# An eight-by-eight choice of the first experts, with steps moved around the match and the values of tiles 5 to 7 spread over later slots

## The diff under test

Five things. `choose` of the very first pair takes its first eight experts from the sums of the two best eights (64 candidates in `cand8`, with ranks of 3 bits) before the second eights are looked for; all other pairs keep their arithmetic. The matmul `rms_sum`, until now issued with `spread`, becomes a step of its own ahead of `copy_query`, and `spread` goes behind `copy_match`. Of the sixteen interleaved key steps of tiles 6 and 7 one goes behind `turn_query`, seven ahead of `copy_match` and eight behind `spread`; the key norm and turn of tile 5 go into the middle of the choice. Gathers 0 and 1 are issued at `choose` 1 and gathers 2 and 3 at `choose` 3. Last, tile 5's value steps lie in slots 0 to 2 (before: slot 0) and those of tiles 6 and 7 in slots 2 to 5 (before: 1 to 4). Cut out below: the declaration of `cand8`, and the entries of the new step in the tables.

```diff
 def query_steps(s, p):
     first = p == 0
-    steps = [("query", s, p, b) for b in range(QUERY_STEPS)] + [("copy_query", s, p)] + [("spread", s), ("norm2", s)] * first
-    steps += [("turn_query", s, p), ("copy_turned", s, p), ("match", s, p), ("copy_match", s, p)] + [("h2", s)] * first
+    steps = [("query", s, p, b) for b in range(QUERY_STEPS)] + [("rms_sum", s), ("norm2", s)] * first + [("copy_query", s, p)]
+    steps += [("turn_query", s, p), ("copy_turned", s, p), ("match", s, p), ("copy_match", s, p)] + [("spread", s), ("h2", s)] * first
     return steps + [("choose", s, p, i) for i in range(CHOOSE)]
...
                     put(("value_out", n))
                 else:
-                    later.extend([(at + 2, ("key_sums", n)), (at + 6, ("key_norm", n)), (at + 10, ("turn_k", n))])
+                    later.append((at + 2, ("key_sums", n)))
+                    if n == AHEAD[0]:
+                        later.extend([(at + 6, ("key_norm", n)), (at + 10, ("turn_k", n))])
     fill(KT)
     put(("turn_k", 3))
-    for step in attention_steps(0) + query_steps(0, 0):
+    last = [("key", n, k) for k in range(KT) for n in LATE[1:]]
+    chain, tail = attention_steps(0), query_steps(0, 0)
+    for step in chain + tail[:tail.index(("spread", 0))]:
         if step == ("copy_match", 0, 0):
-            steps += [("key", n, k) for k in range(KT) for n in LATE[1:]]
+            steps += last[1:KT]
         put(step)
         fill(ROOM.get(step[0], 0) + (step == ("scores", 0, 0)))
-    assert not ahead
-    return steps + [x[1] for x in later] + [("key_sums", LATE[1])]
+        if step == ("turn_query", 0, 0):
+            steps.append(last[0])
+    assert not ahead and not later
+    steps += [("spread", 0)] + last[KT:] + [("choose", 0, 0, 0), ("choose", 0, 0, 1), ("h2", 0)]
+    steps += [("choose", 0, 0, i) for i in (2, 3, 5)] + [("key_norm", AHEAD[1]), ("turn_k", AHEAD[1])]
+    return steps + [("choose", 0, 0, i) for i in (4, 6)] + [("key_sums", LATE[1])]
 PROLOGUE = prologue()
...
             at[first + i * (last - first) // len(steps)].append(step)
     first, *rest = [values_of(n) + [("value_out", n)] for n in LATE]
-    at[0] += first + [("key_norm", LATE[1]), ("key_sums", LATE[2])]
-    at[1] += [("key_norm", LATE[2]), ("turn_k", LATE[1])]
-    at[2] += [("turn_k", LATE[2])]
-    spread([x for steps in rest for x in steps], 1, 5)
+    at[0] += first[:4] + [("key_norm", LATE[1])]
+    at[1] += [("key_sums", LATE[2])] + first[4:6] + [("turn_k", LATE[1])]
+    at[2] += [("key_norm", LATE[2])] + first[6:] + [("turn_k", LATE[2])]
+    spread([x for steps in rest for x in steps], 2, 6)
     spread(query_steps(0, 1), 3, 9)
     for s in range(PIECES):
         for p in range(1, PAIRS):
...
     places = {"W": 2, "T": 2, "K": 1, "V": 1}
     special = {("key", 1): "V", ("value", 0): "W", ("value", 1): "W", ("key", AHEAD[0]): "V", ("value", AHEAD[0]): "K",
-               ("key", LATE[1]): "T", ("key", LATE[2]): "W", ("value", LATE[0]): "W"}
+               ("key", LATE[1]): "W", ("key", LATE[2]): "T", ("value", LATE[0]): "W"}
     kind = {"own": "T", "conv_in": "T", "q": "W", "turn_q": "T", "key": "K", "value": "V", "turn_k": "T", "ln_mean": "T",
             "ln_var": "T", "scores": "W", "turn_probs": "W", "outputs": "T", "combine": "T", "turn_a": "T",
             "w_out": "W", "spread": "W", "turn_h2": "T", "query": "T", "turn_query": "T", "match": "T", "rms_sum": "T"}
...
                 inverse_root(rms2_r[:, s:s + 1]).then_inc(rms2_root, 1)
             def choose(s, p, part):
-                if s == p == 0 and part == 3:
-                    for g in range(AT_ONCE):
+                if s == p == 0 and part in (1, 3):
+                    for g in range(AT_ONCE // 2 * (part == 3), AT_ONCE // 2 * (1 + (part == 3))):
                         gather(g)
             def next_gathers(x):
...
                 for n in range(HALVES):
                     last = pe.matmul(place("spread", s)[:, n * HALF:(n + 1) * HALF], spread2[:, n], scaled[:], start=True, stop=True)
                 last.then_inc(fills("spread", s), 1)
+            def rms_sum(s):
                 pe.wait_ge(rms2_squared, s + 1)
                 begin("rms_sum", s)
                 pe.matmul(place("rms_sum", s)[:, 0:1], ident_dup[:], rms2_part[:], start=True, stop=True).then_inc(fills("rms_sum", s), 1)
...
                 dve.wait_ge(rms2_asked, s + 1)
                 dve.sem_inc(drains("rms_sum", s), 1)
-            def pick_experts(i, some):
-                n = some.stop - some.start
-                grid = [P, n, TOPK]
-                dve.tensor_scalar(sel_ab[:, 0, some], sel_at[:, some], 4, None, ALU.logical_shift_right)
-                then(dve.tensor_scalar(sel_ab[:, 1, some], sel_at[:, some], TOPK - 1, None, ALU.bitwise_and))
+            def pick_experts(i, some, bits=4):
+                n, w = some.stop - some.start, 2 ** bits
+                grid = [P, n, w]
+                dve.tensor_scalar(sel_ab[:, 0, some], sel_at[:, some], bits, None, ALU.logical_shift_right)
+                then(dve.tensor_scalar(sel_ab[:, 1, some], sel_at[:, some], w - 1, None, ALU.bitwise_and))
                 then(dve.tensor_copy(rank_ab[:, :, some], sel_ab[:, :, some]))
                 for c in range(2):
-                    last = dve.tensor_tensor(pick[:, c, some], rank_ab[:, c, some].unsqueeze(2).broadcast_to(grid),
-                                             iota16[:].unsqueeze(1).broadcast_to(grid), ALU.is_equal)
+                    last = dve.tensor_tensor(pick[:, c, some, 0:w], rank_ab[:, c, some].unsqueeze(2).broadcast_to(grid),
+                                             iota16[:, 0:w].unsqueeze(1).broadcast_to(grid), ALU.is_equal)
                 then(last)
                 for c in range(2):
-                    last = dve.tensor_tensor(pick[:, c, some], pick[:, c, some], best_id[:, c].unsqueeze(1).broadcast_to(grid), ALU.mult)
+                    last = dve.tensor_tensor(pick[:, c, some, 0:w], pick[:, c, some, 0:w], best_id[:, c, 0:w].unsqueeze(1).broadcast_to(grid), ALU.mult)
                 then(last)
-                then(dve.tensor_reduce(chosen[:, :, some], pick[:, :, some], AX.X, ALU.add))
+                then(dve.tensor_reduce(chosen[:, :, some], pick[:, :, some, 0:w], AX.X, ALU.add))
                 dve.scalar_tensor_tensor(expert[:, i * TOPK + some.start:i * TOPK + some.stop], chosen[:, 0, some], float(N_KEYS), chosen[:, 1, some],
                                          ALU.mult, ALU.add).then_inc(expert_ready, 1)
...
                 i = s * PAIRS + p
                 slots = slice(i * TOPK, (i + 1) * TOPK)
-                if part in (0, 1):
-                    eight = slice(8 * part, 8 * part + 8)
-                    dve.wait_ge(*empty("match", s, p))
+                lists, grid = (slice(0, 8), slice(8, TOPK)), cand[:].rearrange("p (a b) -> p a b", a=TOPK)
+                def head(half):
                     for c in range(2):
-                        last = dve.max(best[:, c, eight], sub[:, c])
+                        last = dve.max(best[:, c, lists[half]], sub[:, c])
                     then(last)
                     for c in range(2):
-                        last = dve.max_index(best_at[:, c, eight], best[:, c, eight], sub[:, c])
+                        last = dve.max_index(best_at[:, c, lists[half]], best[:, c, lists[half]], sub[:, c])
                     then(last)
-                    if part == 0:
-                        for c in range(2):
-                            last = dve.match_replace(sub[:, c], best[:, c, eight], sub[:, c], TAKEN)
-                        then(last)
-                    return
+                def behead():
+                    for c in range(2):
+                        last = dve.match_replace(sub[:, c], best[:, c, lists[0]], sub[:, c], TAKEN)
+                    then(last)
+                def candidates():
+                    then(dve.tensor_copy(best_id[:], best_at[:]))
+                    then(dve.tensor_tensor(grid, best[:, 0].unsqueeze(2).broadcast_to([P, TOPK, TOPK]),
+                                           best[:, 1].unsqueeze(1).broadcast_to([P, TOPK, TOPK]), ALU.add))
+                def select(half, source):
+                    then(dve.max(sel[:, lists[half]], source[:]))
+                    then(dve.max_index(sel_at[:, lists[half]], sel[:, lists[half]], source[:]))
                 halves = i == 0
-                if part == 2:
-                    then(dve.tensor_copy(best_id[:], best_at[:]))
-                    then(dve.tensor_tensor(cand[:].rearrange("p (a b) -> p a b", a=TOPK), best[:, 0].unsqueeze(2).broadcast_to([P, TOPK, TOPK]),
-                                           best[:, 1].unsqueeze(1).broadcast_to([P, TOPK, TOPK]), ALU.add))
-                if part in (2, 3):
-                    eight = slice(8 * (part - 2), 8 * (part - 2) + 8)
-                    if halves and part == 3:
-                        pick_experts(i, slice(0, 8))
```

(39 more changed lines are left out.)

## The program it belongs to

```python
def peer(h, wq, keys, u_tab, v_tab):          # 16384 experts, 8 heads, 16 of them each
    q = (xc @ wq).reshape(PEER_CHUNK, PEER_HEADS, 2, PEER_QDIM // 2)
    sub = jnp.einsum("thcd,hcnd->thcn", q, keys)
    s_top, i_top = lax.top_k(sub, PEER_TOPK)               # 16 of 128, twice
    cand = s_top[:, :, 0, :, None] + s_top[:, :, 1, None, :]
    sel_s, sel_i = lax.top_k(cand.reshape(..., 256), PEER_TOPK)
    i1 = jnp.take_along_axis(i_top[:, :, 0], sel_i // PEER_TOPK, axis=-1)
    i2 = jnp.take_along_axis(i_top[:, :, 1], sel_i % PEER_TOPK, axis=-1)
    eid = i1 * N_KEYS + i2
    g = jax.nn.softmax(sel_s, axis=-1)
    act = gelu(einsum("thkd,td->thk", u_tab[eid], xc))
    return einsum("thk,thkd->td", g * act, v_tab[eid])
x = x + hybrid_mixer(rmsnorm(x, g1), ...)                  # keys and values of all 1024 tokens
x = x + peer(rmsnorm(x, g2), ...)
```

## Where the time went without the edit

| | before |
|---|---|
| median of 3 executions | 589.91 us (589.91 to 594.77) |
| the profiled execution's own time | 589.53 us |
| its span (core 0; cores 584.9 to 587.4) | 587.4 us |
| busy share of the span: TensorE, VectorE, ScalarE, GpSimd | 71%, 54%, 38%, 29% |
| gathers (software queue) | 134.23 MB, 67.7% of 16 engines' span |
| other loads and stores (hardware queue) | 38.17 MB, 19.7% |
| chain that ended last, largest parts | gathers 45%, sums of rows on TensorE (L865) 5%, dot products (L1331) 6% |
| one gather, issue to landing, median | 20.2 us |

### One profiled run, no edit

One profiled execution on the slowest core, in us unless ns is written; L12 is line 12 of the kernel. 1 busy time (PEld: TensorE's weight loads), 2 busy tenths in 40 slices (PEclk: granted clock), 3 DMA queues, 4 the chain that ended last, 5 costly groups with the idle time before them and its releaser, 6 DMA issues.

```text
span 587.4 us, 5569 instructions; the slowest of 8 cores (584.9 to 587.4 us)
## 1 busy us (share of the span) xinstructions
PE 417.0 (71%) x1722; PEld 191.5 (33%) x1726; DVE 316.0 (54%) x775; ACT 226.1 (38%) x572; POOL 169.0 (29%) x168
## 2 busy tenths in 40 slices
PE   2999988899896677686666557656565764546565
PEld 1897976646663132342122102110210210001100
DVE  3756963332741766924673483475458438543342
ACT  4641266321242275762253334324234333422222
POOL 3010122011335133324233434323433333333300
PEclk9999999999999698999789857675856868575556
DMA  7989744514499999999999999999999999999993
GB/s 225 332 268 330 256 158 152 189 54 144 141 316 325 343 342 331 331 342 316 341 344 339 340 339 330 335 335 335 346 340 326 337 339 343 340 341 335 337 331 115
DMA packets 27181, 172.75 MB, mean 294 GB/s; under 512 B 3984, under 2 KB 4112, under 8 KB 9104
## 3 DMA queue, kind: packets, MB, share of 16 engines
q0 software_dynamic: 18432, 134.23, 67.7%
q1 hardware_dynamic: 8720, 38.17, 19.7%
HBM read 171.86 MB, written 0.52 MB: 293 GB/s over the span
## 4 chain that ended last, share of the span: by engine, by line
DMA 47%; PE 23%; DVE 15%; ACT 8%; issue 5%; POOL 0%; SPq 0%; another core or an unknown queue 0%; DVEq 0%; POOLq 0%; ACTq 0%
DMA rows<-in_table,expert 45%; PE out_ps L742 7%; DVE rows L1331 6%; PE out_ps L865 5%; PE turn_ps L713 2%; PE wide_ps L742 2%; DMA w_kv<-in_w_kv 2%; PE wide_ps L802 2%; DVE conv L1137 1%; ACT act_out L1048 1%; PE wide_ps L721 1%; PE wide_ps L762 1%; ACT diag L1051 1%; ACT act_out L1046 1%; ACT L1046 1%
## 5 line engine op out<-in xcount | busy, mean ns | idle before, releaser
L865 PE MATMUL out_ps<-rows,diag 128*64 128x512 f32 x512 | 195.3, 856 | 142.5 <-ACT diag L1051 141.9
L1331 DVE CUSTOM_DVE_ANT_0 rows<-rows,h 128x1024 f32<-128x1024 f32 x128 | 156.2, 1225 | 153.8 <-DMA rows<-in_table,expert 151.0
L659 POOL DMA_INDIRECT rows<-in_table,expert x128 | 139.9, 1093 | 265.7 <-PE out_ps L865 239.0
L865 PEld LDWEIGHTS out_ps<-rows,diag 128*64 128x64 f32 x512 | 32.7, 171 | 270.8 <-ACT diag L1051 264.8
L1046 ACT ACTIVATE act_out<-act_in 128x1 f32<-128x1 f32 x128 | 25.9, 202 | 245.1 <-DVE act_in L1331 245.0
L1051 ACT ACTIVATE diag<-ident_dup,act_out 128x64 f32<-128x64 f32 x128 | 44.5, 348 | 4.2
L1048 ACT ACTIVATE act_out<-act_out,gate 128x1 f32<-128x1 f32 x128 | 37.7, 294 | 4.2
L664 POOL TENSOR_TENSOR group_r<-group_r,minus_half 128x8 f32<-128x8 f32 x11 | 19.1, 1738 | 53.1 <-DVE group_r L1177 53.0
L742 PE MATMUL out_ps<-w_hi,x_hi 128*128 128x512 f32 x56 | 23.8, 424 | 12.7 <-DVE w_kv_lo L1242 11.0
L742 PE MATMUL out_ps<-w_kv_lo,x_hi 128*128 128x512 f32 x56 | 22.8, 407 | 0.0
L742 PE MATMUL out_ps<-w_hi,x_t_lo 128*128 128x512 f32 x56 | 22.7, 405 | 0.0
(11 more groups left out here) (192 smaller groups left out, 557.2 us busy)
## 6 DMA issues: line engine op xcount, KB each, us to landing
wq_pair<-in_wq SPq DMA_DIRECT2D x3, 2048.0 KB, 10.0
w_conv<-in_w_conv SPq DMA_DIRECT2D x5, 1024.0 KB, 12.6
w_kv<-in_w_kv SPq DMA_DIRECT2D x8, 512.0 KB, 11.7
x_tok<-in_x_tok SPq DMA_DIRECT2D x8, 512.0 KB, 13.2
w_out<-in_w_out SPq DMA_DIRECT2D x1, 4096.0 KB, 15.6
wq_late<-in_wq SPq DMA_DIRECT2D x2, 2048.0 KB, 14.9
x_t<-in_x_t SPq DMA_DIRECT2D x5, 512.0 KB, 8.3
w_q<-in_w_q SPq DMA_DIRECT2D x1, 2048.0 KB, 16.7
```

Of the source, the lines that this page charges most:

```text
L659: pool.indirect_dma_start(rows[b][:], None, table, bass.IndirectOffsetOnAxis(ap=expert[:, g:g + 1], axis=0)).then_inc(gathered[b], 16)
L865: last = pe.matmul(sum_place(g // SLOTS, half), diag[g % DIAGS][:], rows[ROW_PLACE[g]][:, D + half * HALF:D + (half + 1) * HALF], start=Fa ...
L1331: dve.tensor_tensor_reduce(out=row[:, 0:D], in0=row[:, 0:D], in1=h2[g // SLOTS][:], scale=1.0, scalar=0.0, op0=ALU.mult, op1=ALU.add, accu ...
```

## Measured

The edit cost 1.0% of the run time.

The changed kernel takes 597.89 us (median of 4 executions, 593.23 to 600.93), the kernel before beside it 590.21 us. The ratio is 1.0104, with a 95% interval of 1.0058 to 1.015: slower by about 1%. The profiled execution took 600.93 us. Its spans by core show that two things are mixed in it. Each row of this view gives a core, its span and its mean granted TensorE clock.

The account below looks back on a forecast made before the run. From about 155 us the DMA queues were taken to bound the kernel. First gathers some 6 us earlier, about 5 us of it kept at the opening and carried to the end, gave 585.0 us, between 581.0 and 589.5.

Parts of the forecast that it names:

- The front: Start of the stage: choice starts at about 140.8 us, some 4 us left to the first gather, at about 145 instead of 151.3.
- I leave the opening where it is: TensorE before the opening: about 2.5 us fewer waits against about 2.5 us more work ahead; opening stays at 181.95 us.
- the other side: Value steps' later slots hold sums and opening back over 8 us, queues run dry, 593 us; slower by over 1%: 0.05.
- The earlier gathers and sums let all eight land before the opening: Gathers before the opening: of eight (8.39 MB), 2.0 MB were left, 5.8 us at 340 GB/s; all now land by then.
- kept: about 5 us: At the opening: of the 6 us by which the first gathers come earlier, about 5 us remain.
- Carried unchanged to the end: From the opening to the kernel's end: the DMA queues stay full, so the gain of about 5 us reaches the end.
- The rate: DMA queues: 340 GB/s, used to turn the 2.0 MB left before the opening into 5.8 us.

## Looking back

### Why the prediction was wrong

I had forecast 585.0 us (581.0 to 589.5); it measured 597.89 us with a ratio of 1.0104. Two cores of the chip ran at a lower granted clock in two of the four executions. "Undisturbed cores" are those with a mean granted clock of 0.77 or more; on them the changed kernel took 589.35 us against 586.6 us before. "The opening" is the moment at which four more row buffers come free, when tile 7's last value is done and the ninth gather can be sent.

**The cause.** The later slots for the value steps of tiles 5 to 7 hold back the opening, and the DMA queues are part empty ahead of it. With these slots alone moved, the kernel took 591.85 us on undisturbed cores against 586.75 us before, and the opening went from 181.4 to 190.8 us. With everything of the change but these slots (and the steps of piece 1, the second 64 tokens, in their old places) it was faster than before, at a ratio of 0.9968 (0.995 to 0.9985); with the slots added to that, 1.0047 (1.0025 to 1.007), which is 4.5 us on undisturbed cores.

**The front: right.** I forecast the choice to start at 140.8 us, to need 4 us, and the first gather at 145 us. It was 139.7, 3.8 and 145.1 us on core 7; the median first gather was at 146.1 us. Gathers 2 and 3 moved by 1.2 us (forecast 1 to 2).

**"I leave the opening where it is": the step that failed.** I set about 2.5 us of waits that TensorE would lose against about 2.5 us of work that comes ahead of the last value. The work was right: a sum of 1.08 us, a query quarter of 1.08 us and a turn of 0.44 us. The waits had the wrong sign. Between 151 us and the opening TensorE waited 1.1 us before and 4.2 us after, on core 4. Before, all eight values of tile 5 stood in front of the first sum and covered the time until its row came. Spread out, they leave TensorE standing for the first two sums (1.4 us) and for tile 7's norm (2.3 us), which had been moved a slot on as well; 0.5 us are the copy for the turn. The loss of waits that I had counted is there only while the values keep their old slots: with them put back the opening came 2.5 us earlier than before (178.9 us). In the changed kernel it came at 187.8 us, 6.4 us later instead of 0. I had named this as the other side, with a delay of over 8 us and 593 us, and gave a time slower by over 1% a chance of 5%.

On core 4, whose opening moved by 7.4 us, work and waits are 5.7 us; about 1.7 us more go with the clock. On four of the six undisturbed cores, 4 and 7 among them, the stretch from 161 to 171 us shows a mean granted clock of 0.83 to 0.86, behind the wait of 2.3 us: an estimate of a third of the stretch at the lower level (1.2 GHz), worth 10 x 0.17 us. Cores 3 and 6 waited 1.4 us there instead and kept the upper level (2.4 GHz). Core 6:

```profile
161.00:171.00 10.00, 8.61 (x38) 5.72 (x37) 5.19 (x10) 3.30 (x9) 3.63 (x3) 1.00 0.81 283
```

From the first gather to the opening these two took 39.5 us and the other four 42.0 to 42.1 us: 0.9 us of shorter wait and 1.6 us of clock. What makes the wait 2.3 or 1.4 us long is the power of tile 7's norm on GpSimd. It took 2.57 us on the four cores, where a dot product on VectorE had started 0.18 us ahead of it, and 1.67 us on cores 3 and 6, where the dot product's row came later and it started 0.1 us behind. Core 7 and core 6:

```profile
161.47 2.57 POOL L671 TENSOR_TENSOR group_r<-group_r,minus_half 128x8 f32<-128x8 f32 x1 [2.85 <-DVE group_r L1186]
161.84 1.67 POOL L671 TENSOR_TENSOR group_r<-group_r,minus_half 128x8 f32<-128x8 f32 x1 [2.85 <-DVE group_r L1186]
```

**"The earlier gathers and sums let all eight land before the opening" (kept: about 5 us): too large, whatever the slots.** Gathers 4 to 7 go when a sum on TensorE frees a row buffer, and the sums follow TensorE's order and not the first gather. With the value steps in their old slots gathers 0 and 1 came 5.2 us earlier than before and gathers 4 to 7 only 1.8 to 2.5 us; on core 4 the last of the eight went at 176.3 us, and VectorE still waited for its row at 184.5 us, behind the opening (178.8 us). A lead of 1.4 MB at 161 us was 0.5 MB at 191 us. In the changed kernel gather 6 came 1.3 us later than before and gather 7 only 0.2 us earlier, so the queues fell to a share of 0.59 from 171 to 181 us (core 7), the lead of 1.5 MB at 161 us was 0.2 MB at 181 us, and with the late opening it was a lag of 0.7 MB at 191 us. So even the best of these kernels kept 1.5 us and not 5.

**"Carried unchanged to the end": wrong too, and found only by experiment.** With the value steps in their old slots the opening was 2.5 us earlier than before (178.9 against 181.4 us), and the kernel ended only 0.7 us sooner. A step that the change splits in two had made the list of piece 1's steps one longer. Spread evenly over slots, that put a row maximum ahead of a dot product on VectorE, which stood before it for 7.2 us. With all of piece 1's steps put back as well, the kernel ended 1.5 us sooner than before.

The Trainium skill, "Perfetto Trace Analysis", section "Tensor Engine Instruction (MATMUL, LD_WEIGHTS)", says that ScalarE, VectorE and GpSimd are strict FIFO. By that rule, the trace agrees: the dot came right behind the maximum, at 226.61 us (core 4, old value slots).

**The rate: right.** Full queues carried 331 to 344 GB/s before (200 to 260 us); I had used 340.

The Trainium skill, "HBM Reference", section "Specifications (TRN2)", gives about 358 GB/s as a core's share of its memory domain. The stretches named lie 4 to 8% below it.

**The measured 1.04% is more than the change's own price.** In two of its four executions cores 0 and 1 had a low mean clock (0.75 to 0.76); the traced one shows 0.81 from 85 us on, where both kernels run the same steps. On undisturbed cores the change costs 2.75 us, 0.5%. On those two cores the opening came at 196 to 198 us. How often the changed kernel meets that clock, compared with the kernel before, stays open; in the experiments' runs both the kernel before and its variants show it.

What also stays open: where the kernel with values ended one slot earlier (opening 185.5 us, 589.7 us on undisturbed cores) lost its lead. That it lost it between 240 and 260 us is measured; that the order of piece 1 did it there was not tried. Putting piece 1's steps back brought nothing with the late opening (589.7 against 589.35 us); there the queues were full from 240 to 260 us in both (0.97 or more).

### What to carry to other kernels

When the number of outstanding transfers is capped by buffers that some other work has to free, an earlier first transfer is worth only as much as that freeing comes earlier as well; write down what stands in the freeing engine's queue ahead of it, item by item, and for each whether what it waits for will be there. Work that fills the time before a wait is not slack: spreading it out exposes the wait. And where steps are placed by an even spread over slots, splitting one step can move many others; compare the two lists of steps over the whole kernel before pricing the part that was meant.

### What the runs showed of the hardware

- A granted clock of 0.81 of full speed (2.4 GHz) came on pairs of cores. In the profiled run of the changed kernel cores 0 and 1 had it and cores 2 and 3 of the same die did not (1.00 from 130 to 151 us). It came between 80 and 90 us, and core 0 still had it from 181 to 191 us.
- A wait of 2.3 us on TensorE went with a drop of the mean granted clock of 161 to 171 us to 0.83 to 0.86 on four cores of the changed kernel; a wait of 1.4 us went with none on the other two. The longer wait doesn't always bring the drop: with piece 1's steps in their old places two of eight cores waited 2.3 us and stayed at 1.00 (first gather to opening 40.5 us, the other six 42.0 us).
- A GpSimd power of 128x8 elements beside a dot product on VectorE depends on which starts first. Where the dot product had started up to 0.2 us ahead, the power took 2.54 to 2.75 us; where it started behind, 1.64 to 1.67 us, as much as alone. That holds for every such pair between 150 and 185 us in the eight traces.
